# Eight more search steps of the widest block in the two-attention phase, with the units reordered

### What does this kernel compute?

```python
_, idx = lax.top_k(score, n_top)                 # n_top = 512 // 4 = 128
...
s = jnp.einsum('bqhd,bqkd->bhqk', qb, kg).astype(jnp.float32) * scale
p = masked_softmax(s, (idx <= q_pos[None, :, None])[:, None])
...
log_1m = jnp.where(mask, jax.nn.log_sigmoid(-z), 0.0)
after = lax.cumsum(log_1m, axis=3, reverse=True) - log_1m
a = jnp.where(mask, jnp.exp(jax.nn.log_sigmoid(z) + after), 0.0)
```

### What does the change do?

The cut between the two phases goes from step 44 to step 36, so the joined attention runs 36 steps, spread over its units as before, and the two-attention phase runs 12, one in each of its units 0 to 11. The units of the two-attention phase are put in another order: blocks 0 to 2 of the selected attention for both pairs of heads first, then block 3 for both; each is still beside a stick unit of the opposite width. The wait for the last mask goes from unit 6 to unit 12.

```diff
-TOP_CUTS = (0, 32, 44)
+TOP_CUTS = (0, 32, 36)
+LAST_WIDE = 12
...
-                    if i == 2 * (QB - 1):
+                    if i == LAST_WIDE:
                         pe.wait_ge(k.flag("select_made"), k.at(k.flag("select_made"), rows_done(steps)))
                     score(k, select[i], s_bank(i)).then_inc(s_scored, 1)
...
-                    take_top(k, dve, index, share(steps, i, 4) if i < 4 else (), steps.start)
+                    take_top(k, dve, index, share(steps, i, LAST_WIDE) if i < LAST_WIDE else (), steps.start)
...
-        stick = [stick[QB * (i // 8) * 2 + 2 * (QB - 1 - i % 8 // 2) + i % 2] for i in range(len(stick))]
+        turns = [(h0, qb) for h0 in range(0, HEADS, 2) for qb in range(QB - 1)] + [(h0, QB - 1) for h0 in range(0, HEADS, 2)]
+        stick = [stick[4 * h0 + 2 * (QB - 1 - qb) + h] for h0, qb in turns for h in range(2)]
...
-            late_phase(k, stick, units, select, range(TOP_CUTS[2], TOP_STEPS * (QB - 1)))
+            late_phase(k, stick, [units[4 * h0 + 2 * qb + h] for h0, qb in turns for h in range(2)], select, range(TOP_CUTS[2], TOP_STEPS * (QB - 1)))
```

### What did one profiled run look like?

The page is one execution under the profiler, slowest core; times in us unless marked ns, Lnnn a source line. Parts: engine busy times, 40 slices in busy tenths (PEclk is TensorE's granted clock), DMA queues, the critical chain, the costliest instruction groups (busy, mean ns, idle before and its releaser), DMA issues. The chain is left out here.

```text
span 3305.7 us, 37165 instructions
## 1 busy us (share of the span) xinstructions
PE 3223.7 (98%) x14844; PEld 2554.6 (77%) x14844; DVE 1470.8 (44%) x2228; ACT 1268.8 (38%) x2190; POOL 403.8 (12%) x309
## 2 busy tenths in 40 slices
PE   9999999999999999999989999999999998999998
PEld 7767678878888888877666888878887866678886
DVE  4154523244243333444785433353334478563333
ACT  3344643234232222234674423242222456642222
POOL 0421424410000000003420000000000244100000
PEclk9999999999999999999999999999999999999999
DMA  4211313323333333232001233323332310023322
GB/s 156 90 45 39 94 59 107 97 83 96 102 96 96 97 99 98 96 112 90 26 14 51 90 99 92 102 83 96 98 99 83 131 52 14 20 86 100 96 96 71
DMA packets 76060, 276.91 MB, mean 84 GB/s; under 512 B 8688, under 2 KB 8944, under 8 KB 75632
## 3 DMA queue, kind: packets, MB, share of 16 engines
q1 hardware_dynamic: 75888, 274.54, 26.3%
HBM read 272.41 MB, written 2.10 MB: 83 GB/s over the span
## 5 line engine op out<-in xcount | busy, mean ns | idle before, releaser
L545 ACT ACTIVATE w_hi<-raw_slabs 128x1024 fp32r<-128x1024 f32 x489 | 516.8, 1057 | 1235.2 <-PE ps L585 1128.9
L560 DVE TENSOR_TENSOR w_lo<-raw_slabs,w_hi 128x1024 fp32r<-128x1024 f32 x372 | 455.0, 1224 | 713.2 <-ACT w_hi L545 713.1
L585 PE MATMUL ps<-in_hi,w_hi 128*128 128x512 f32 x1840 | 719.5, 391 | 5.1 <-DVE in_lo L914 5.1
L585 PE MATMUL ps<-in_hi,w_lo 128*128 128x512 f32 x1840 | 716.4, 389 | 0.0
L585 PE MATMUL ps<-in_lo,w_hi 128*128 128x512 f32 x1840 | 716.3, 389 | 0.0
L585 PE MATMUL ps<-parts,w_hi 128*128 128x512 f32 x2240 | 694.0, 391 | 0.9 <-DVE scratch L1530 0.8
L560 POOL TENSOR_TENSOR w_lo<-raw_slabs,w_hi 128x1024 fp32r<-128x1024 f32 x117 | 289.1, 2473 | 2233.5 <-ACT w_hi L545 2216.6
L585 PEld LDWEIGHTS ps<-parts,w_hi 128*128 128x128 f32 x2240 | 420.4, 188 | 92.7 <-issue 4.3
L585 PE MATMUL ps<-parts,w_lo 128*128 128x512 f32 x1120 | 436.1, 389 | 0.0
L585 PEld LDWEIGHTS ps<-in_hi,w_hi 128*128 128x128 f32 x1840 | 345.5, 188 | 83.2 <-DVE in_lo L914 9.2
L585 PEld LDWEIGHTS ps<-in_lo,w_hi 128*128 128x128 f32 x1840 | 345.5, 188 | 72.2 <-issue 1.0
(11 more groups left out here) (314 smaller groups left out, 3621.7 us busy)
## 6 DMA issues: line engine op xcount, KB each, us to landing
raw_slabs<-weights SPq DMA_DIRECT2D x503, 512.0 KB, 3.5
big<-rope SPq DMA_DIRECT2D x2, 2304.0 KB, 8.7
x_resid<-xT SPq DMA_DIRECT2D x8, 256.0 KB, 5.0
outT<-x_resid SPq DMA_DIRECT2D x8, 256.0 KB, 2.0
const_cols<-consts SPq DMA_DIRECT2D x1, 836.0 KB, 9.3
scratch<-brow SPq DMA_DIRECT2D x1, 768.0 KB, 9.5
vector_cols<-vec SPq DMA_DIRECT2D x2, 45.5 KB, 9.6
vector_cols<-vec SPq DMA_DIRECT2D x1, 68.5 KB, 3.3
```

The source lines that it names most:

```text
L545: self.nc.scalar.activation(self.w_hi[:, m % SPLIT, :], self.raw[:, n % RAW, :], ACT.Copy)\
L560: (self.nc.gpsimd if i is None else self.nc.vector).tensor_tensor(self.w_lo[:, m % SPLIT, :], self.raw[:, n % RAW, :], self.w_hi[:, m % SP ...
L585: mm = k.nc.tensor.matmul(out, lhsT, rhs, start=(c == 0 and m == 0), stop=(last and m == 2))
```

### What were the times without the change?

| What | Value |
|---|---|
| Median of 3 runs | 3310.18 us (3307.85 to 3311.92) |
| Profiled execution, its own time | 3307.53 us |
| Span of the profiled execution | 3305.7 us |
| TensorE matmul busy | 3223.7 us (98%) |
| VectorE busy | 1470.8 us (44%) |
| ScalarE busy | 1268.8 us (38%) |
| GpSimd busy | 403.8 us (12%) |

### Did it help?

New time over old: 1.0043, so close to no change.

The changed kernel takes 3322.03 us (median of 8 runs, 3317.72 to 3330.52) against 3309.49 us of the kernel before beside it (8 runs, 3306.82 to 3316.42): a ratio of 1.0043, with a 95% interval of 1.0032 to 1.0053. It is slower by 12.5 us (3330.52 stands twice among the eight; without the second the median is 3321.83). The runs of every kernel here fall into groups some 7 us apart (the 28 of the kernel before beside the first experiments: 3307 to 3310 and 3315 to 3317 us), so a median moves by some us with how many of the runs fall into each. The profiled execution of the changed kernel, with a span of 3328.7 us, is the longest of its runs: its joined attention of the first layer begins at 1606.8 us, that of the kernel before at 1595.3 us.

A forecast was written before the change was run, and what follows sets the result against it. Neither phase was taken as bound by one engine alone. Per layer, a 5 us gain and an 8 us loss made 3 us more, 6 in all, shaded to 4: 3314 us, range 3300 to 3327.

The forecast's parts named there:

- a gain of 5 us per layer in the joined attention: Joined attention: eight search steps leave, about 11 us of VectorE work per layer, of which 5 us was reckoned as gain.
- a loss of 8 us per layer in the two-attention phase: Two-attention phase: eight units slowed by a step, some 7 us, plus 1 us for the later mask, about 8 us per layer.
- 4 to 5 us of the relief: Last quarter of the joined attention, VectorE setting the pace: 4 to 5 us felt; the other 7 fall where TensorE is busy.
- some 7 us: Two-attention phase: eight units with a step take 3.5 to 4.0 us, about 0.9 us more each, some 7 us per layer.
- say 1 us more: Two-attention phase: the first wide selected unit waits for a mask ready only after unit 11, 1 us more per layer.
- shaded its sum by 2 us: Whole kernel: the 6 us loss was shaded to 4 because a smoother attention tail may hold the clock up.

The follow-up runs named there:

- the first experiments: Four kernels made from the changed one (order alone, eight steps left out, eight steps done twice, no mask wait); the kernel before beside them had a median of 3309.66 us.

### Why the prediction came out as it did

The prediction had the right sign and a range that held the time, but 3314 us is 8 us short of the measured 3322. It had a gain of 5 us per layer in the joined attention and a loss of 8 us per layer in the two-attention phase. Both terms were too large, and the one for the gain by far the most: the gain came to 0.3 us, the loss to 4.8 us in one layer and, with a dip of the clock told below, to 7.4 in the other. The two errors pull the sum in opposite ways, so the right sign and a time within the range owe something to luck.

**The main cause.** The eight search steps, about 11 us of VectorE work per layer, went to units of the two-attention phase where VectorE had 6.6 us to spare in the 37.4 us of the first twelve units. After the change VectorE is busy for 41.12 of 41.70 us there and sets the pace, and the phase goes from 53.3 to 58.1 us in the layer in which the clock held. It can be split into parts by experiments. With the new order and the later wait alone, the steps where they were, the phase took 53.5 us and the kernel 3309.3, as before. With the steps in the new units but no wait for the mask, it took 56.0 us and the kernel 3313.1. So 0.2 us of the 4.8 are the order, 2.5 the slower units and 2.1 the standstill of TensorE at unit 12, 2.85 us long, until the last mask is written. With the eight steps done in both phases the kernel took 3320.6 us, nearly what the changed one takes: the loss hangs on what the second phase got, not on what the first one gave. By the medians the wait for the mask, with all that follows it, is more than its 2.1 us per layer: without it the kernel was 8.9 us faster than the changed one. The wait itself is 4.2 of these, and the lower clock behind it 2.6 in the one layer where the profiled execution had it; the rest is open. Writing the mask two units sooner didn't help (3322.4 us): TensorE then waited 2.61 us for a scan that stood behind VectorE's steps, so the wait is a part of VectorE's backlog.

**The step that failed: "I reckon a gain of 5 us in each layer".** The prediction let 4 to 5 us of the relief reach the last quarter of the joined attention, took VectorE to set the pace there, and counted them in full. Timed from its unit 8 through its drain (the time from its last row maximum to the first of the two-attention phase), the joined attention went from 86.9 to 86.1 us in one layer and from 86.3 to 86.5 in the other: a gain of 0.3 us on the mean. With the eight steps left out altogether the kernel was no faster than before (3311.8 us beside 3309.7). Two readings went wrong. First, VectorE alone doesn't set the pace. In the last quarter, from unit 48 to the last maximum, VectorE had only two steps less (8 in place of 10, some 2.8 us), and the stretch fell from 24.25 to 23.59 us. From unit 8 to the last maximum it had 8.6 us less to do, and 77.5 us became 75.4 and 75.6; TensorE was busy for 70 of the 77.5. With the steps cut to 32 columns, 26 us less VectorE work than in the kernel before, the stretch still took 72. So the relief was worth only 2 us there. Second, even those 2 us were lost in the drain, which grew from 9.4 and 8.8 us to 10.7 and 10.9. With 36 steps spread over the units the third step from the end falls in front of the last but one maximum; with 44 it falls behind it. VectorE's timeline, first the kernel before and then the changed one, around that step:

```profile
1681.87 0.29 DVE L2036 TENSOR_REDUCE stats<-ps 128x1 f32<-128x128 f32 x1
1682.07 0.68 DVE L3047 MAX8 stats<-big 128x8 f32<-128x512 f32 x1
...
1683.84 0.69 DVE L2822 TENSOR_TENSOR in_hi<-big,in_hi 64x512 fp32r<-64x512 f32 x1
```

```profile
1689.88 0.69 DVE L3048 MAX8 stats<-big 128x8 f32<-128x512 f32 x1
...
1691.28 0.28 DVE L2037 TENSOR_REDUCE stats<-ps 128x1 f32<-128x128 f32 x1
...
1692.73 1.12 DVE L2823 TENSOR_TENSOR in_hi<-big,in_hi 64x512 fp32r<-64x512 f32 x1 [0.92 <-ACT in_hi L2818]
```

After the change ScalarE gets that maximum later, so its copy comes later, and VectorE waits 0.92 us for the copy ahead of the last two steps, which have the last reciprocal behind them. That the place of this step makes the longer drain is read from the traces (8.8 to 9.5 us in the runs with 44 steps, 10.5 to 11.0 with 36 of full width); no run moved that step alone, so it isn't shown.

**The mis-sized term: "some 7 us" for eight slower units, "say 1 us more" for the mask.** The prediction charged eight units with a step 0.9 us each, and the new wait for the mask 1 us. From unit 4 to unit 11 of the two-attention phase the units with a step take 3.3 to 3.7 us, 3.6 on the mean, as forecast at the low end; before they took 2.95 on the mean where the prediction had 2.8. That is 4.6 us over these seven distances in place of 7 over eight. Without the wait for the mask part of it is won back in the last units, for which TensorE has worked ahead by then, and 2.5 us of the phase are left. So the slower units cost 2.5 us in place of 7, and the wait for the mask 2.1 in place of 1.

**The clock went the other way.** The prediction shaded its sum by 2 us because a smoother joined attention might hold the granted clock of TensorE up (given as a share, 1.00 for 2.4 GHz). The drain of the joined attention was at 0.69 in both layers after the change (0.71 and 0.93 before). A new dip stands behind the mask: in the second layer the granted clock was 0.56 for the 6.6 us behind the wait, and from unit 12 to unit 13 it took 4.9 us there in place of 2.9, so that this phase took 60.7 us in place of 58.1. In the first layer the same wait of 2.85 us was followed by 1.00:

```profile
1744.00:1750.60 6.60, 6.60 (x50) 5.36 (x51) 4.29 (x11) 4.44 (x16) 1.79 (x3) 1.00 0.02 5
```

The net of the measured terms is 4.0 us in one layer and 7.6 in the other, with the dip in the second: 11.6 us, beside the 12.5 of the medians. The remaining 0.9 us is within the spread of the runs, and how often the dip comes in runs without a profile isn't known.

### What carries over to other kernels?

Busy 90% is no proof that an engine sets the pace: look at the others in the same stretch, and at who waits for whom; in the joined attention 26 us less VectorE work bought 5.5 of 77.5 us. Work moved into idle time costs nothing only up to that idle time, so set the slack of the receiving stretch (6.6 us) against what it is given (about 11 us). When a result is needed at a fixed unit, steps spread right up to that unit turn every delay of the engine into a wait of its reader, and doing them sooner didn't help here, where the engine was full.

### What did the runs show of the hardware?

A wait of TensorE of under 3 us was followed by a lower granted clock in some cases and not in others. The wait for the last mask, 2.85 us long, comes six times in the profiled executions of three kernels. Behind it the clock was 1.00 in one layer of the changed kernel and 0.56 over 6.6 us in the other. In the kernel whose steps of the joined attention were cut to 32 columns it was 0.75 and 0.76 over the 6.8 us from unit 12 on, in the two layers, and the two-attention phase took 59.7 us in both; with the eight steps done in both phases it was 1.00 and the phase took 58.1 us in both layers. So three of the six were followed by a lower clock; what decides it isn't shown. Against those 58.1 us a stretch at the lower clock cost 1.6 to 2.6 us. The figures are means of a stretch, with 1.00 for 2.4 GHz. The Trainium skill (TensorE: Matmul & The Clock Gate, section "Part 1: The HAM clock gate") says that the array's clock is at either 1.2 or 2.4 GHz; by that, 0.56 is a stretch spent mostly at the lower one, which agrees with the 4.9 us from unit 12 to unit 13.

The same dips make two executions of the same code differ. Over the 40 us from 250 us on, code that the change doesn't touch ran at a granted clock of 0.79 with 166 matmuls in the profiled execution after the change, and at 1.00 with 214 before.
